# Second layer's input projection: slabs two to four in three rounded passes, split on ScalarE and VectorE

**Profiler page.** The page is one execution under the profiler, slowest core; times in us unless marked ns, Lnnn a source line. Parts: engine busy times, 40 slices in busy tenths (PEclk is TensorE's granted clock), DMA queues, the critical chain, the costliest instruction groups (busy, mean ns, idle before and its releaser), DMA issues.

```text
span 1379.7 us, 20579 instructions
## 1 busy us (share of the span) xinstructions
PE 1351.1 (98%) x7876; PEld 1144.3 (83%) x7876; DVE 1028.8 (75%) x1242; ACT 816.7 (59%) x832; POOL 83.9 (6%) x95
## 2 busy tenths in 40 slices
PE   8999999999999999999999999999999999999996
PEld 4888788999988887878888888888888888888875
DVE  4688355555545783479888898898988988988986
ACT  3443534444333435367777777777777777777765
POOL 1000000000000000000030010010200200100501
PEclk9999999999999999999999999999999999999999
DMA  9675595665556651589799899899898998998992
GB/s 379 283 312 214 203 384 228 232 238 196 191 188 248 267 214 65 201 312 333 279 403 422 345 410 422 319 420 404 339 424 350 383 423 328 419 422 319 364 403 103
DMA packets 63400, 427.40 MB, mean 310 GB/s; under 512 B 7337, under 2 KB 7337, under 8 KB 15074
## 3 DMA queue, kind: packets, MB, share of 16 engines
q1 hardware_dynamic: 54880, 397.30, 72.9%
q10 hardware_dynamic: 5202, 17.52, 3.2%
q0 software_dynamic: 3248, 11.63, 2.6%
HBM read 412.61 MB, written 13.88 MB: 309 GB/s over the span
## 4 chain that ended last, share of the span: by engine, by line
PE 89%; DVE 6%; DMA 2%; ACT 2%; issue 1%; SPq 0%; DVEq 0%; ACTq 0%
PE ps L935 21%; PE ps L937 21%; PE ps L936 21%; PE ps L784 8%; PE ps L907 4%; PE ps L661 2%; PE ps L734 2%; DMA ring<-in_moe_w 2%; PE ps L1102 1%; DVE slab_lo L1978 1%; DVE uT L1695 1%; PE ps L646 1%; DMA ring<-in_mod_w 1%; PE ps L1034 1%; ACT slab_hi L1459 1%
## 5 line engine op out<-in xcount | busy, mean ns | idle before, releaser
L1978 DVE TENSOR_TENSOR slab_lo<-ring,slab_hi 128x2048 fp32r<-128x2048 f32 x264 | 602.8, 2290 | 74.9 <-ACT slab_hi L1459 73.8
L1459 ACT CAST slab_hi<-ring 128x2048 fp32r<-128x2048 f32 x261 | 498.1, 1909 | 133.8 <-PE ps L937 126.9
L935 PE MATMUL ps<-slab_hi,tokens_hi 128*128 128x512 f32 (+1 forms) x768 | 291.0, 379 | 1.8 <-DVE slab_lo L1978 1.8
L937 PE MATMUL ps<-slab_hi,tokens_lo 128*128 128x512 f32 (+1 forms) x768 | 286.9, 374 | 0.0
L936 PE MATMUL ps<-slab_lo,tokens_hi 128*128 128x512 f32 (+1 forms) x768 | 284.9, 371 | 0.0
L935 PEld LDWEIGHTS ps<-slab_hi,tokens_hi 128*128 128x128 f32 x768 | 144.3, 188 | 27.1 <-DVE slab_lo L1978 3.2
L937 PEld LDWEIGHTS ps<-slab_hi,tokens_lo 128*128 128x128 f32 x768 | 144.2, 188 | 27.1
L936 PEld LDWEIGHTS ps<-slab_lo,tokens_hi 128*128 128x128 f32 x768 | 144.4, 188 | 25.1
L784 PE MATMUL ps<-hT,ring 128*128 128x264 f32 x704 | 161.1, 387 | 1.2 <-ACT hT L1201 1.2
L784 PEld LDWEIGHTS ps<-hT,ring 128*128 128x128 f32 x704 | 132.1, 190 | 23.9 <-issue 2.4
L1923 DVE TENSOR_TENSOR slab_lo<-ring,slab_hi 128x2048 fp32r<-128x2048 f32 (+1 forms) x34 | 75.8, 2229 | 89.2 <-ACT slab_hi L1385 89.2
(11 more groups left out here) (398 smaller groups left out, 1663.8 us busy)
## 6 DMA issues: line engine op xcount, KB each, us to landing
ring<-in_moe_w SPq DMA_DIRECT2D x264, 1024.0 KB, 11.4
ring<-in_mod_w SPq DMA_DIRECT2D x48, 1024.0 KB, 7.6
ring<-in_ffn_w SPq DMA_DIRECT2D x30, 1024.0 KB, 5.1
ring<-in_w_in SPq DMA_DIRECT2D x24, 1024.0 KB, 6.1
ring<-in_w_out SPq DMA_DIRECT2D x8, 1024.0 KB, 8.8
S<-in_state_hgrn ACTq DMA_DIRECT2D x2, 2048.0 KB, 10.0
out_new_S_sample<-S ACTq DMA_DIRECT2D x8, 512.0 KB, 7.6
y_rows_hbm<-y_rows ACTq DMA_DIRECT2D x7, 512.0 KB, 8.8
```

The source lines that it names most:

```text
L935: mm(out, x, w, start=start, stop=False)
L937: return mm(out, xl, w, start=False, stop=stop)
L1459: cp(wH[t % 3][:, :], w).then_inc(s_hi, 1)
L1978: tt(wL[t % 3][:, :], w, wH[t % 3][:, :].bitcast(fp32), ALU.subtract).then_inc(s_lo, 1)
```

**Timings so far.**

- three runs: 1378.83, 1380.81, 1380.91 us (median 1380.81)
- the profiled execution: 1381.47 us, its span 1379.7 us
- granted TensorE clock: 0.994 of full speed over the span
- busy share: TensorE 98%, its weight loads 83%, VectorE 75%, ScalarE 59%, GpSimd 6%
- chain that ended last: TensorE 89%, VectorE 6%, DMA 2%, ScalarE 2%, issue 1%
- lines 935 to 937 (rounded products) on that chain: 63% of the span
- line 784 (input projection) on that chain: 8% of the span
- line 1385, high part of a feed-forward slab on ScalarE: 34 times, mean 1866 ns
- line 1923, its low part on VectorE: 34 times, mean 2229 ns
- busy from 440 to 450 us: TensorE 10.00, VectorE 8.56, ScalarE 5.32 us

**Task.**

```python
h = rmsnorm(x, norm1_g[l]) * (1.0 + sc1) + sh1
u = h @ w_in[l]                               # (264, 1024) @ (1024, 3072)
xa, ga, qb, fb, ib, gb = jnp.split(u, ...)    # six groups of 512 columns
xc, convN = causal_conv(xa, conv0, conv_w[l], conv_b[l])
hseq, hN = rglru(xc, h0, ...)                 # gates, then a scan over the tokens
f = lb + (1.0 - lb) * jax.nn.sigmoid(fb)
q = jax.nn.silu(qb); k = 1.0 - f; logf = jnp.log(f)
o, SN = hgrn2_chunked(q, k, v, logf, S0)
...                                           # output projection, then a routed feed-forward (layer 1)
```

**Change tried.** Slabs 1, 2 and 3 of the second layer's input projection (blocks 2 to 7) are computed from high and low parts in three rounded passes each. ScalarE writes the high part of each slab to memory that is free until later in the layer, and VectorE writes the low part over the slab in the ring. The tokens are split in the same way after the last chunk has its shift. VectorE waits, before it writes the first level's differences, until slab 3 has been used.

```diff
--- before.py
+++ after.py
@@ -54,6 +54,7 @@
             return ctx.enter_context(nc.semaphore(name))
 
         ring = sb("ring", [P, R, SLAB])
+        ring_at = nc.sbuf_base - 4 * R * SLAB
         x_at = nc.sbuf_base
         xT = sb("xT", [P, KC, N])
         h_at = nc.sbuf_base
@@ -117,6 +118,11 @@
         assert 6 * 4 * SLAB <= mixed_end - mixed
         wH, wL = split_at("slab", 3, mixed, SLAB)
         (hH,), (hL,) = split_at("tokens", 1, short + 4 * 4608, 1024)
+        inL = nc.alloc_sbuf_tensor_at("in_slab_lo", [P, R, SLAB], f32r, offset=ring_at)
+        inH = [nc.alloc_sbuf_tensor_at(f"in_slab_hi{n}", [P, SLAB], f32r, offset=mixed + 4 * at_)
+               for n, at_ in enumerate((0, 2560, 2560 + SLAB))]
+        hinH = nc.alloc_sbuf_tensor_at("in_h_hi", [P, KC, N], f32r, offset=y_at)
+        hinL = nc.alloc_sbuf_tensor_at("in_h_lo", [P, KC, N], f32r, offset=short)
         h2R = nc.alloc_sbuf_tensor_at("h2_rows", [P, 3, D], fp32, offset=u_at)
         picked = nc.alloc_sbuf_tensor_at("picked_rows", [P, D], fp32, offset=u_at + 4 * 5184)
         sel = nc.alloc_sbuf_tensor_at("chosen", [P, 3, LOT], fp32, offset=short + 4 * 3072)
@@ -306,6 +312,10 @@
         s_oc = sem("vector_outputs")
         s_vec = sem("vector_outputs_stored")
         s_fhH = sem("h_hi")
+        s_ihH = sem("in_h_hi_ready")
+        s_ihL = sem("in_h_lo_ready")
+        s_iwH = sem("in_slab_hi_ready")
+        s_iwL = sem("in_slab_lo_ready")
         s_fhL = sem("h_lo")
         s_fwH = sem("ffn_slab_hi")
         s_fwL = sem("ffn_slab_lo")
@@ -778,7 +788,17 @@
                     elif j == 2:
                         pe.wait_ge(s_mod, MODS_BEFORE_IN[l])
                     ms = slice(j % 2 * P, (j % 2 + 1) * P)
-                    for k in range(KC):
+                    split = l and j // 2 in IN_SPLIT
+                    if split:
+                        n = j // 2 - IN_SPLIT[0]
+                        pe.wait_ge(s_ihL, 1)
+                        pe.wait_ge(s_iwL, n + 1)
+                        wh = inH[n][:, :].rearrange("p (k n) -> p k n", k=KC)
+                        wl = inL[:, SLOT["w_in", 1, j // 2][0], :].rearrange("p (k n) -> p k n", k=KC)
+                        for k in range(KC):
+                            last = products(ps[U_BANKS[j % 3]][:, 0:N], wh[:, k, ms], wl[:, k, ms],
+                                            hinH[:, k, :], hinL[:, k, :], k == 0, k == KC - 1)
+                    for k in () if split else range(KC):
                         if j == 0:
                             pe.wait_ge(s_h, KC * l + k + 1)
                         last = mm(ps[U_BANKS[j % 3]][:, 0:N], w[:, k, ms], hT[:, k, :],
@@ -1208,13 +1228,24 @@
             add_shift(0, 0, (4, 5))
             add_shift(0, 0, (6, 7))
 
+            def in_slab_high(n):
+
+                s_, loads, _ = SLOT["w_in", 1, IN_SPLIT[n]]
+                act_.wait_ge(full[s_], 16 * loads)
+                A(inH[n][:, :], ring[:, s_, :], ACT.Copy).then_inc(s_iwH, 1)
+
             def layer(l):
                 if l:
                     act_.wait_ge(s_ms, 3 * l + 1)
                     rsqrt(rs[:, :], ps[NORM_BANK[2 * l]][:, 0:N]).then_inc(s_rs, 1)
                 if l:
+                    in_slab_high(0)
                     add_shift(l, 0)
                 copy_rows(BEFORE_IN[l])
+                if l:
+                    act_.wait_ge(s_hs, 2 * l)
+                    act_.wait_ge(s_h, KC * (l + 1))
+                    A(hinH[:, :, :], hT[:, :, :], ACT.Copy).then_inc(s_ihH, 1)
 
                 def store_states(l, i):
 
@@ -1240,6 +1271,8 @@
 
                     if j in FOUR_AFTER[l]:
                         copy_rows((FOUR_AFTER[l][j],))
+                    if l and j in IN_HIGH_AFTER:
+                        in_slab_high(IN_HIGH_AFTER[j])
                     if j == 3:
                         act_.wait_ge(s_u, U * l + 4)
                         A(FB, FB, ACT.Exp, scale=-1.0).then_inc(s_fe, 1)
@@ -1683,13 +1716,25 @@
                 dve.wait_ge(c_dve, ch.n)
                 return tt(xT[:, c, T:N], xT[:, c, T:N], tmp, ALU.add)
 
+            def in_slab_low(n):
+
+                s_ = SLOT["w_in", 1, IN_SPLIT[n]][0]
+                dve.wait_ge(s_iwH, n + 1)
+                tt(inL[:, s_, :], ring[:, s_, :], inH[n][:, :].bitcast(fp32), ALU.subtract).then_inc(s_iwL, 1)
+
             def layer(l):
                 if l:
                     modulate(l, 0, G1)
+                    in_slab_low(0)
+                    dve.wait_ge(s_ihH, 1)
+                    tt(hinL[:, :, :], hT[:, :, :], hinH[:, :, :].bitcast(fp32), ALU.subtract).then_inc(s_ihL, 1)
                 if BEFORE_IN[l]:
                     dve.wait_ge(s_mtr, FIRST + 4 * BEFORE_IN[l][-1] + 4)
                 for g in BEFORE_IN[l]:
                     mod_four(g)
+                if l:
+                    in_slab_low(1)
+                    in_slab_low(2)
                 dve.wait_ge(s_fe, l + 1)
                 ch(ts(FB, FB, 1.0, None, ALU.add))
                 ch(V.reciprocal(FB, FB))
@@ -1709,6 +1754,8 @@
                                                0.0, ALU.mult, ALU.add)
                 ins.then_inc(s_b, 1)
                 dve.wait_ge(s_b, l + 1)
+                if l:
+                    dve.wait_ge(used, USED["w_in", 1, IN_SPLIT[-1]])
 
                 def diff(v):
                     h2 = 1 << (v - 1)
@@ -2260,6 +2307,8 @@
 EARLY_SCALED = 3
 WARM = (6, 3)
 BUSY = (1, 4)
+IN_SPLIT = (1, 2, 3)
+IN_HIGH_AFTER = {0: 1, 2: 2}
 
 WIDE = (512,) * (F // 512) + (F % 512,)
 NB = len(WIDE)
```

**Predicted.** The prediction took TensorE to bound this stretch almost everywhere, with VectorE's gate chain setting the gain. An earlier chain start, -1.0 us, plus clock risk, +0.6, gave -0.4 us: likeliest 1380.3 us, range 1378.2 to 1382.2.

**After the run.** Change in run time: +0.20%.

| | runs | median us | lowest to highest |
|---|---|---|---|
| before | 13 | 1380.08 | 1378.67 to 1382.08 |
| changed | 13 | 1384.04 | 1378.57 to 1387.82 |

The ratio of the changed kernel to the one before is 1.0020, 95% interval 1.0011 to 1.0029: slower, by 1.5 to 4.0 us. The means are 1380.06 and 1383.14 us. The profiled execution of the changed kernel, however, is one of its short ones: 1379.86 us, span 1378.1 us. So its trace can't show where the time of the median went; it shows what the change did to the schedule.

The account below looks back on a forecast made before the run.

Parts of the forecast that it names:

- TensorE's work shrinks by 4.0 us: Second layer's input projection: six blocks go from plain fp32 to rounded passes, each saving 0.66 us of TensorE's work.
- Only 1.0 us reaches the end, because the gate chain starts 1.0 us earlier: VectorE's gate chain, after block 3, starts near 429.3 instead of 430.25; the same work follows, so 1.0 us is gained.
- 0.5 was said: Start of block 0: the first slab's high part on ScalarE holds the shifts, so block 0 starts 0.5 us later.
- The wait grows to 3.3 us: TensorE's idle time ahead of the recurrence's first level, waiting for VectorE's gate chain, grows from 0.70 to some 3.3 us.
- The clock's cost, taken as half of a risk of 1.6 us, +0.6 us: After TensorE's longer idle time the granted clock may dip, costing 1.6 us; half that risk was entered as +0.6 us.
- its fall at 588 to 592 us: Granted clock of 0.60 over 588 to 592 us after weak activity, said to have cost 1.6 us there.
- The strongest way to slower, late low parts plus a fall, 1383.6 us: Late low parts hold blocks 2 to 6 by 2 us and the clock dips by 1.6 us; slower by over 0.2%: 0.11.

Follow-up runs that it names:

- the second series: The changed kernel run again, no edit, on the same chip as the follow-up runs: median 1382.27 us of 12, ratio 1.0009 to the kernel before.
- the two kernels with products left out: Kernel before, nothing split, six chunk products of blocks 4 to 7 left out, in two selections: 1479.74 us (routing altered) and 1383.24 us (routing kept).
- the first series: The changed kernel as first measured against the kernel before: median 1384.04 us of 13 beside 1380.08, ratio 1.0020.
- the last comparison: Changed kernel with seven products filling the wait ahead of the first level and three ahead of block 0, against the kernel before: median 1381.64 us, ratio 1.0000.

**Why the prediction was wrong.**

The prediction said 1380.3 us, within 0.2% of before, in a range of 1378.2 to 1382.2. Measured were 1384.04 us against 1380.08, ratio 1.0020 with an interval of 1.0011 to 1.0029. The executions that lost time did so with a lower granted clock of TensorE, and the price put on that was too small.

**Main cause.** The change takes work from TensorE in a stretch where it then waits for VectorE's gate chain (from the sigmoid to the running sum) ahead of the first of the recurrence's nine levels. That wait grows from 0.70 to 3.21 us, and behind such a wait TensorE's granted clock can fall from 2.4 to 1.2 GHz (1.00 to 0.50 in the windows). Leaving out six products (2.7 us) of blocks 4 to 7 in the kernel before, with nothing split, gave a wait of 3.37 us and 1383.24 us beside 1380.71 (ratio 1.0018, 1.0007 to 1.0029), and its trace shows the fall: the granted clock is 0.81 and 0.76 in the two windows of 4 us from 448 us, and the 48 instructions that follow the wait take 10.67 instead of 9.01 us. In the changed kernel, with this wait and the one ahead of block 0 filled with products and all the split work in place, the mean was 1381.03 us beside 1381.14 of the kernel before (error 0.6). The loss over many executions follows the mean clock: 0.9923 and 0.9930 in two series of the changed kernel, 0.9955 in 29 executions of the kernel before (beside the second series; beside the first its clocks weren't kept), at 0.95 us for each 0.001. By the clocks that is 2.4 to 3.0 us lost, for 1.0 us gained.

**TensorE's work shrinks by 4.0 us: right.** A rounded block takes 2.93 us, a plain one 3.56; busy time fell from 1351.1 to 1347.0 us.

**Only 1.0 us reaches the end, because the gate chain starts 1.0 us earlier: right.** Taken from the end of the root, chain and first level come 0.97 us earlier. Block 0 started 2.34 us after the root of the normalisation (410.72 to 413.06), before 2.05 us (411.70 to 413.75), so 0.3 us later where 0.5 was said. The low part of the tokens was ready at 420.22, before it was needed, and that of the last split slab at 428.35, just when the chain wanted VectorE.

**The wait grows to 3.3 us: right**, 3.21 us.

**The clock's cost, taken as half of a risk of 1.6 us, +0.6 us: this step failed.** Half of 1.6 is 0.8 and not 0.6, and 0.4 off the 1380.81 of before is 1380.4 and not 1380.3; neither slip matters here. The price of one fall was well sized (1.66 us where it was seen). What was mis-sized is the loss over many executions: the term was 0.6 us, and the mean clock says 2.4 to 3.0. One execution's trace, from which the prediction took its fall at 588 to 592 us, doesn't show how the executions differ. Over the traces the clock falls near 12, between 20 and 40, and near 165, 215, 450, 545 and 590 us, at two to four of these places in each execution and not at the same ones. The three timed runs before, within 2.1 us, didn't show that spread: the 13 of the changed kernel lie up to 9.25 us apart, with mean clocks of 0.989 to 0.995. The changed kernel was profiled twice with the same 3.2 us of wait and kept its full clock behind it both times, while each of the two kernels with products left out was profiled once and lost it behind 3.37 us. Whether that lies in the executions or in the length of the wait, these four can't tell. The Trainium skill, "TensorE: Matmul & The Clock Gate", part 1, section "What's actually happening", says that the window in which activity is judged runs freely and isn't tied to the kernel's start. The spread of the mean clocks within one kernel is in keeping with that; no run here sets the start of a window and so shows it.

**The strongest way to slower, late low parts plus a fall, 1383.6 us: near only in the number.** No low part came late in the trace (those of the tokens and of the first split slab were ready at 420.22 and 417.06 us, block 2 started at 420.62), so that the median came near it is luck.

**What stays open.** Which falls make up the loss. The one behind the first-level wait cost 1.66 us where it was seen. It takes 1.72 us of full clock (0.19 and 0.24 of the two windows of 4 us), which is 0.0012 of the span, and the mean clock differed by 0.0018 in the kernel with six products left out and by 0.0025 to 0.0032 in the changed one. So, as an estimate from these numbers, one such fall in every execution would do for the kernel with products left out (the difference has an error of 0.0006), but is too little for the changed kernel (errors of 0.0007 and 0.0006), where falls elsewhere seem to have become more frequent too. The traces show that the other falls don't stay the same: in six of the eight profiled executions the clock was 0.83 from 586 to 596 us and 1.00 from 542 to 547 us; in the two that fell behind the wait it was 1.00 and 0.66.

The account doesn't close on the first series either. By the clocks 2.4 to 3.0 us were lost and 1.0 gained, which leaves 1.4 to 2.0; the means were 3.1 us apart there (error 0.8) and 1.2 us in the repeat (1382.25 beside 1381.02, error 0.7; ratio 1.0009, 0.9997 to 1.0021). How much slower the change is, is known less well than the 1.0020 suggests.

With only the first-level wait filled the kernel had 1381.54 us on average at a clock of 0.9936, 0.7 us under the changed one with an error of 0.9; with the wait ahead of block 0 (1.5 us, 1.2 before) filled too, 1381.03 us at 0.9947. So the start of the stage may count as well, but the two kernels differ by less than their errors. No long execution of the changed kernel was profiled, so where its clock fell was not seen directly. That the split work as such adds nothing is shown only within the error of 0.6 us of the last comparison.

**What to carry to other kernels.**

On an engine that is 98% busy, taking work from a stretch that already ends in a wait for another engine gains nothing there. It makes the wait longer, and TensorE's clock may pay for it afterwards. Look for the wait ahead of which the saved work lies; shorten the other engine's chain first, or move the saving to blocks that TensorE really bounds. And when times differ by 0.2%, set the mean granted clock of every execution beside its time: at equal clock one sees roughly what the schedule gained, and in the clocks what it cost.

**What the runs showed of the hardware.**

- Leaving 2.7 us of TensorE's work out made a kernel slower by 0.18% (0.07 to 0.29%).
- An execution's time and mean granted clock are tied: correlations of -0.78 to -0.97 within the series, 0.95 us for each 0.001 (0.8 to 1.3 singly), over a spread of 3 to 9 us of one and the same kernel.
- A fall of the clock behind a wait of 3.37 us began only when products were running again: they started at 449.68 us, the clock was 1.00 up to 450 us, 0.63 from 450 to 452 and 0.52 from 452 to 454 us (the kernel with products left out and the number of lots kept).
- One expert's tokens passing 128 cost a whole further lot, some 98 us (1479.74 us beside 1380.60): where a part is left out ahead of the routing, the number of lots must be kept, or the time is of something else.
